# A mixture-of-experts kernel: fixed experts visited once, fewer doubled ranks, rows turned in pairs, row stores on another queue

**Profile.** How to read it: one execution, slowest core, us unless ns; L and a number is a source line. 1 busy time by engine, 2 the same in 40 slices (tenths; PEclk the granted TensorE clock), 3 DMA queues, 4 the chain that set the end, 5 groups by cost and what they waited for, 6 DMA issues and landing times. The chain is left out here.

```text
span 3869.0 us, 47824 instructions
## 1 busy us (share of the span) xinstructions
PE 3412.1 (88%) x18511; PEld 2201.0 (57%) x18511; DVE 1466.5 (38%) x2508; ACT 811.9 (21%) x1529; POOL 235.0 (6%) x337
## 2 busy tenths in 40 slices
PE   7998997799999598785999996987999899779997
PEld 4534766333333487563333334865887678468876
DVE  2026663200000523663000005545555584365554
ACT  2013652111111302642111111132110111121101
POOL 0000110111111100001111110000000000000000
PEclk9998999899999699997999997998999999889999
DMA  7086813589998324006899994212332164023321
GB/s 273 10 295 155 212 38 155 214 334 393 403 402 353 126 71 99 1 23 268 340 402 406 405 378 132 81 45 60 94 96 93 49 95 69 23 66 98 111 76 52
DMA packets 318812, 676.43 MB, mean 175 GB/s; under 512 B 52501, under 2 KB 240994, under 8 KB 263207
## 3 DMA queue, kind: packets, MB, share of 16 engines
q1 hardware_dynamic: 301836, 642.07, 48.3%
q0 software_dynamic: 16160, 31.50, 2.5%
q10 hardware_dynamic: 627, 0.24, 0.0%
HBM read 643.31 MB, written 52.95 MB: 180 GB/s over the span
## 5 line engine op out<-in xcount | busy, mean ns | idle before, releaser
L1953 DVE TENSOR_TENSOR moe0b_hidden<-moe0b_hidden,moe0b_wide_ps 64x512 f32<-64x512 f32 x43 | 29.7, 691 | 516.9 <-ACT moe0b_hidden L1950 516.9
L1938 PE MATMUL moe0b_wide_ps<-moe_raw,moe0b_feats 128*64 128x512 f32 x464 | 208.4, 598 | 9.4 <-DMA moe_raw<-in_moe_w_up 8.7
L1953 DVE TENSOR_TENSOR moe1b_hidden<-moe1b_hidden,moe1b_wide_ps 64x512 f32<-64x512 f32 x40 | 27.7, 692 | 494.3 <-ACT moe1b_hidden L1950 494.3
L1938 PE MATMUL moe1b_wide_ps<-moe_raw,moe1b_feats 128*64 128x512 f32 x440 | 201.1, 607 | 10.5 <-DMA moe_raw<-in_moe_w_up 9.8
L1939 PE MATMUL moe0b_wide_ps<-moe_raw,moe0b_feats 128*64 128x512 f32 x464 | 208.6, 599 | 0.0
L1939 PE MATMUL moe1b_wide_ps<-moe_raw,moe1b_feats 128*64 128x512 f32 x440 | 201.3, 607 | 0.0
L1938 PEld LDWEIGHTS moe0b_wide_ps<-moe_raw,moe0b_feats 128*64 128x64 f32 x464 | 61.3, 137 | 129.4 <-issue 127.0
L1938 PEld LDWEIGHTS moe1b_wide_ps<-moe_raw,moe1b_feats 128*64 128x64 f32 x440 | 58.9, 139 | 125.9 <-issue 123.4
L1945 PE MATMUL moe0b_result_ps<-moe_raw,moe0b_columns 128*64 128x512 f32 x272 | 124.0, 598 | 0.5 <-ACT moe0b_columns L2120 0.5
L1946 PE MATMUL moe0b_result_ps<-moe_raw,moe0b_columns 128*64 128x512 f32 x272 | 123.9, 598 | 0.0
L1945 PE MATMUL moe1b_result_ps<-moe_raw,moe1b_columns 128*64 128x512 f32 x232 | 105.9, 598 | 0.8 <-ACT moe1b_columns L2120 0.5
(11 more groups left out here) (708 smaller groups left out, 8709.2 us busy)
## 6 DMA issues: line engine op xcount, KB each, us to landing
moe_raw<-in_moe_w_down SPq DMA_DIRECT2D x96, 1024.0 KB, 28.1
moe_raw<-in_moe_w_gate SPq DMA_DIRECT2D x84, 1024.0 KB, 27.9
moe_raw<-in_moe_w_up SPq DMA_DIRECT2D x84, 1024.0 KB, 28.3
all_ahead<-in_ffn_w_up SPq DMA_DIRECT2D x88, 512.0 KB, 5.1
all_h<-in_moe_w_gate SPq DMA_DIRECT2D x28, 1024.0 KB, 27.2
all_h<-in_w_ada SPq DMA_DIRECT2D x20, 1024.0 KB, 5.0
all_h<-in_moe_w_up SPq DMA_DIRECT2D x20, 1024.0 KB, 28.7
ffn_down<-in_ffn_w_down SPq DMA_DIRECT2D x40, 512.0 KB, 3.6
```

The costliest lines, as they stand in the source:

```text
L1938: nc.tensor.matmul(wide_ps[n][LOW, :], feats[n][:, c, :], gate[:, at], start=c == 0, stop=c == DC - 1)
L1953: return nc.vector.tensor_tensor(hidden[n][HIGH, :], hidden[n][HIGH, :], wide_ps[n][HIGH, :], ALU.mult)
```

**Old kernel.**

| | before |
|---|---|
| time, median of 3 | 3866.51 us (3861.91 to 3869.08) |
| the profiled execution | 3870.87 us, its span 3869.0 us |
| TensorE busy | 3412.1 us, 88% |
| VectorE, ScalarE, GpSimd busy | 38%, 21%, 6% |
| mean granted clock of TensorE | 0.941 |
| DMA | 676.43 MB, mean 175 GB/s |
| gating products on VectorE, layer 0 and layer 1 (one for each block run) | 43 and 40 |
| turns of gathered rows on TensorE, layer 0 | 344 passes of 64x64, 47.1 us busy |
| turns of whole token tiles in routing | 16 passes of 128x128 in 2.0 us |
| DMA on the software queue, 704 to 712 and 712 to 735 us (gathers of the four visits to the fixed experts in layer 0) | 0.20 MB and 0.10 MB; a row is 4 KB |

**Computes.**

```python
def hier_moe(h, w_rg, b_rg, w_re, b_re, w_gate, w_up, w_down):     # h: tokens x 1024, 32 experts in 4 groups
    pg = softmax(h @ w_rg + b_rg)                                  # choose one group
    g_sel = argmax(pg); p_gsel = pg[g_sel]
    le_sel = (h @ w_re + b_re).reshape(n, 4, 8)[:, g_sel]          # then two of its 8 experts
    top_p, top_i = top_k(softmax(le_sel), 2)
    gate_w = p_gsel * top_p / sum(top_p)
    experts = g_sel * 8 + top_i
    # for each expert e, over the tokens x that chose it:
    #   y = (silu(x @ w_gate[e]) * (x @ w_up[e])) @ w_down[e]      # 1024 -> 512 -> 1024
    # output: for each token, the sum of its two y, weighted by gate_w
```

**Patch.**

- The plan: experts 0 and 1 are given the last two ranks in place of the first two, still come first in the list, and have one visit each instead of two. Ranks with two visits: 8 in layer 0 (before, 10 with the fixed two), 4 in layer 1 (before, 8 with the fixed two); the third visit of layer 0 stays, with the most loaded expert that isn't fixed. The list has 41 visits in place of 43, and 36 in place of 40.
- The rows of two visits are gathered into one buffer of 128 partitions and turned together by eight transposes at full width; one copy by ScalarE takes both.
- In routing, the stores of the token rows are issued by ScalarE, not by the sync engine; the exponential of the gap and the product for the ranks stand ahead of rows 4 and 5.

```diff
     e = np.arange(N_EXPERTS, dtype=np.float32)
-    k["tie"] = np.tile(N_EXPERTS - 1.0 - e + np.where(e < FIXED, (FIXED - e) * 65536.0, 0.0), (PART, 1))
+    k["tie"] = np.tile(N_EXPERTS - 1.0 - e - np.where(e < FIXED, (e + 1.0) * 65536.0, 0.0), (PART, 1))
 
...
-        self.doubles, self.third = (10, 1) if n_tok == TOK else (8, 0)
+        self.doubles, self.third = (8, 1) if n_tok == TOK else (4, 0)
         self.extra = (2 * n_tok - 2) // SLOTS
         self.main = N_EXPERTS + self.doubles + self.third
         self.blocks = self.main + self.extra
         self.most = -(-n_tok // SLOTS)
-        heavy, light = list(range(FIXED, self.doubles)), list(range(self.doubles, N_EXPERTS))
-        ranks = list(range(FIXED))
+        heavy, light = range(self.doubles), range(self.doubles, N_EXPERTS - FIXED)
+        ranks = list(range(N_EXPERTS - FIXED, N_EXPERTS))
+        share = [n * len(light) // (2 * len(heavy)) for n in range(2 * len(heavy) + 1)]
         for n, rank in enumerate(heavy):
-            ranks += light[(2 * n) * len(light) // (2 * len(heavy)):(2 * n + 1) * len(light) // (2 * len(heavy))]
-            ranks.append(rank)
-            ranks += light[(2 * n + 1) * len(light) // (2 * len(heavy)):(2 * n + 2) * len(light) // (2 * len(heavy))]
+            ranks += [*light[share[2 * n]:share[2 * n + 1]], rank, *light[share[2 * n + 1]:share[2 * n + 2]]]
         self.visits = []
         for rank in ranks:
-            self.visits.append(Visit(rank, 0, rank))
+            self.visits.append(Visit(rank, rank))
             if rank < self.doubles:
-                self.visits.append(Visit(rank, 1, N_EXPERTS + rank))
-            if self.third and rank == FIXED:
-                self.visits.append(Visit(rank, 2, N_EXPERTS + self.doubles))
+                self.visits.append(Visit(rank, N_EXPERTS + rank))
+            if self.third and rank == 0:
+                self.visits.append(Visit(rank, N_EXPERTS + self.doubles))
         self.count = len(self.visits)
         phases = []
         for s in range(self.count + 1):
@@ -1493,12 +1492,11 @@
                 phases += [("wide", s, h) for h in range(2)]
             if s:
                 phases += [("down", s - 1, j) for j in range(2)]
-        self.order, self.freed, self.done = [], {}, {}
+        self.order = [(rank, k) for rank in ranks for k in range(PIECES)]
+        self.freed, self.done = {}, {}
         for n, (what, s, part) in enumerate(phases):
             rank = self.visits[s].rank
             for k in ((2 * part, 2 * part + 1) if what == "wide" else (WIDE_PIECES + part,)):
-                if (rank, k) not in self.freed:
-                    self.order.append((rank, k))
                 self.freed[rank, k] = n + 1
...
@@ -1568,7 +1566,7 @@
             sp.dma_start(t[:], self.K[name]).then_inc(self.consts_in, 16)
         sp.dma_start(self.half_row[:], self.K["half_row"][:, 0:self.plan.blocks]).then_inc(self.consts_in, 16)
         for n in range(FIXED * PIECES):
-            self.weights.fetch(sp, n, self.plan.order[n][0])
+            self.weights.fetch(sp, n, self.plan.order[n][0] - N_EXPERTS + FIXED)
...
@@ -1583,7 +1581,8 @@
     NT = n_tok // PART
     plan = ExpertPlan(n_tok)
     EXTRA, BLOCKS, MAIN, N = plan.extra, plan.blocks, plan.main, plan.count
-    AHEAD = FIXED * PIECES
+    AHEAD, LAST = FIXED * PIECES, N_EXPERTS - FIXED
+    PAIRS = -(-N // 2)
...
         half_rows = sb("half_rows", [PART, BLOCKS], I32)
-        rows_in = [sb(f"rows_in{n}", [SLOTS, D]) for n in range(2)]
+        rows_in = [sb(f"rows_in{n}", [PART, D]) for n in range(2)]
         token_now = sb("token_now", [SLOTS, 1], I32)
...
 
-        def gather_visit(s):
-            at = plan.visits[s].number
-            gather(rows_in[s % 2][:], slot_token[0:SLOTS, at:at + 1], gathered[s % 2])
+        def gather_pair(m):
+
+            for s in visits_of(m):
+                at, rows = plan.visits[s].number, half(s)
+                gather(rows_in[m % 2][rows, :], slot_token[0:SLOTS, at:at + 1], gathered[m % 2])
+
+        def visits_of(m):
+            return range(2 * m, min(2 * m + 2, N))
+
+        def half(s):
+            return slice(s % 2 * SLOTS, (s % 2 + 1) * SLOTS)
+
+        def gathers_until(m):
+            return sum(len(visits_of(n)) for n in range(m % 2, m + 1, 2))
 
         def chosen_expert(rank):
 
-            return rank if rank < FIXED else nc.sync.value_load(order[rank:rank + 1, 0:1], min_val=0, max_val=N_EXPERTS - 1)
+            return rank - LAST if rank >= LAST else nc.sync.value_load(order[rank:rank + 1, 0:1], min_val=0, max_val=N_EXPERTS - 1)
 
         norm_stage(nc, P, f"ffn{l}", modulate_jobs(P, l, 1, spans), 0, ahead=inputs, squares_in=P.ahead)
...
 
                 @block.sync
                 def _(sp):
-                    for t in range(NT):
-                        sp.wait_ge(rows_act, t + 1)
-                        sp.dma_start(P.h_dram[t * PART:(t + 1) * PART, :], h_rows[:, t % ROWS]).then_inc(rows_out[t % ROWS], 16)
                     sp.wait_ge(order_ready, 1)
                     e, loaded = None, None
...
                         for c in range(DC):
                             last = nc.tensor.transpose(turned[t % 2][:, c * PART:(c + 1) * PART], P.h[:, c, at:at + PART], P.ident[:])
                         last.then_inc(turned_ready, 1)
+
+                    for t in range(ROWS):
+                        row(t)
                     pe.wait_ge(chosen_ready, 1)
                     pe.wait_ge(inputs.consts_in, inputs.n_consts)
 
                     nc.tensor.matmul(rank_ps, earlier[:], either[:], start=True, stop=True)
                     last = nc.tensor.matmul(count_ps, P.ones[:], either[:], start=True, stop=True)
                     last.then_inc(rank_ready, 1)
+                    for t in range(ROWS, NT):
+                        row(t)
                     for n in range(2 * NT):
                         j, t = divmod(n, NT)
...
                     pool.wait_ge(slots_taken, 1)
-                    gather_visit(0)
-                    gather_visit(1)
+                    gather_pair(0)
+                    gather_pair(1)
 
...
                         if t >= ROWS:
                             act.wait_ge(rows_out[t % ROWS], 16 * (t // ROWS))
                         nc.scalar.activation(h_rows[:, t % ROWS, :], turned[t % 2][:], ACT.Copy).then_inc(rows_act, 1)
+                        act.wait_ge(rows_act, t + 1)
+                        act.dma_start(P.h_dram[t * PART:(t + 1) * PART, :], h_rows[:, t % ROWS]).then_inc(rows_out[t % ROWS], 16)
 
...
                     act.wait_ge(group_ready, 1)
                     nc.scalar.activation(group_exp[:], group_exp[:], ACT.Exp).then_inc(group_expd, 1)
-                    for t in range(2, NT):
+                    for t in range(2, ROWS):
                         row(t)
                     act.wait_ge(gap_ready, 1)
                     nc.scalar.activation(gap[:], gap[:], ACT.Exp).then_inc(gap_expd, 1)
+                    for t in range(ROWS, NT):
+                        row(t)
 
...
                     for c in range(DC):
-                        last = nc.tensor.transpose(feats_ps[n][:, c, :], by_chunk[:, c, :], P.ident[LOW, LOW])
+                        last = nc.tensor.transpose(feats_ps[:, c, :], by_chunk[:, c, :], P.ident[:])
                     return last
...
 
-                def wide_half(n, gate, up, h):
+                def wide_half(n, x, gate, up, h):
                     for c in range(4 * h, 4 * h + 4):
                         at = slice((c % 4) * D_EXPERT, (c % 4 + 1) * D_EXPERT)
-                        nc.tensor.matmul(wide_ps[n][LOW, :], feats[n][:, c, :], gate[:, at], start=c == 0, stop=c == DC - 1)
-                        last = nc.tensor.matmul(wide_ps[n][HIGH, :], feats[n][:, c, :], up[:, at], start=c == 0, stop=c == DC - 1)
+                        nc.tensor.matmul(wide_ps[n][LOW, :], x[:, c, :], gate[:, at], start=c == 0, stop=c == DC - 1)
+                        last = nc.tensor.matmul(wide_ps[n][HIGH, :], x[:, c, :], up[:, at], start=c == 0, stop=c == DC - 1)
...
                                                      bounds_check=2 * BLOCKS * SLOTS - 1, oob_is_err=False).then_inc(stored[s % 2], 16)
 
                     extras = nc.gpsimd.value_load(n_extra[0:1, 0:1], min_val=0, max_val=EXTRA)
-                    for s in range(2, N + 2):
-                        if s < N:
-                            pool.wait_ge(feats_ready, s - 1)
-                            gather_visit(s)
-                        if s >= 3:
-                            store(s - 3)
+                    for s in range(N):
+                        m = s // 2 + 2
+                        if s % 2 == 0 and m < PAIRS:
+                            pool.wait_ge(feats_ready, m - 1)
+                            gather_pair(m)
+                        if s:
+                            store(s - 1)
                     store(N - 1)
 
```

(58 more changed lines are left out.)

**Effect.** Run time went down by 1.1%.

| | before | after |
|---|---|---|
| time, median of 4 runs each | 3866.53 us | 3823.76 us |
| span of the profiled execution | 3869.0 us | 3825.4 us |
| mean granted clock of TensorE | 0.941 | 0.933 |

The ratio is 0.9887, 95% interval 0.9868 to 0.9906: 1.1% faster, 43 us, about half of the 85 us that were forecast. No block went through the serial loop: VectorE's gating products number 41 and 36, as many as there are visits.

A forecast was written before the change was run, and what follows sets the result against it. Both expert stages were taken as held by TensorE and the DMA engines, almost level: 3866.5 - 48 (first layer, with its sooner start) - 37 (second layer) = 3781.5 us. Predicted 3781 us, 8 in 10 between 3764 and 3804.

The forecast's parts named there:

- the serial loop: End of expert stage: experts losing their second block with over 64 rows cost some 36 us each; none expected, four give 3925 us.
- A visit costs TensorE 12.2 us; an expert's weights take longer than one visit.: Both expert stages: a visit costs 12.2 us, an expert's pieces with rows about 16.2 us; doubled visits let weights catch up.
- sixteen passes and 2.0 us: Turning gathered rows: sixteen passes at full width cost 2.0 us a pair, against eight turns at 1.1 us a visit.
- The fixed experts' second visits, at the very start, leave the stream idle.: Start of both expert stages: visiting two fixed experts twice keeps the ring full while nothing streams; that DMA time is missing later.
- Layer 1: the stream ends 471 us behind the first freed slot and TensorE 5 us behind the stream; the weights keep 12 of the 49 us of dropped visits.: Second layer: DMA sets the end, 191 MB at 405 GB/s from about 1813 to 2284 us, plus 5; 37 us less.
- the 405 of the forecast: Weight stream in the expert stages: the rate in GB/s at which the prediction priced pieces and rows.
- Layer 0: 500 us of TensorE's work and 8 us of stalls; the stream, with 485 us, is level.: First layer: 41 visits, TensorE and DMA level, stalls added; start about 699, end about 1209 us, 48 us less.
- The wait of 11.7 us for the exponential goes; layer 0 starts at about 699 us, 10.6 us sooner.: Routing ahead of layer 0: VectorE's 11.7 us wait for the gap's exponential, behind row stores, goes; visits start about 699 us.
- the "under 1 us" of the forecast: Routing: row stores on ScalarE's queue cost it under 1 us and leave the weights' queue.
- Turning two blocks at once moves little.: Turning gathered rows for TensorE: joining two visits' turns changes little, 2.0 us a pair against 1.1 us a visit.

**Why the prediction was half right.**

The direction and the mechanism held; the size was twice too large, 85 us for 43. **The main cause of what was measured: the new list drops six visits, 73 us of TensorE's work, but in both layers the weight stream then sets the end, and much of that work had only filled time that the stream needs anyway.** The new list of visits alone, with its order of loads, took 3825.5 us in the kernel before against 3869.1, as much of a gain as the whole change brings. From the first turn of gathered rows to the end of the last down product (called the visits of a layer from here on) that kernel was 20.4 us shorter in layer 0, for 24.5 us of work dropped, and 19.8 us shorter in layer 1, for 49. With half of the down weights of layer 1 left out of the loads, the changed kernel's visits there were 54.8 us shorter than those of the kernel before with the same loads; with all of them loaded, 20.3 us.

- *A visit costs TensorE 12.2 us; an expert's weights take longer than one visit.* Right for the kernel before: 12.25 us. In the changed kernel a visit costs 11.7 us. The forecast gave the turning of a pair sixteen passes and 2.0 us; there are eight, and they took 1.16 us, against 1.10 us for a single visit before. So TensorE had 23 and 20 us less to do in the two layers than was forecast, and the stream took nearly all of it back: the visits were 3.3 and 0.5 us shorter than with the new list alone. That turning in pairs "moves little" came true for another reason than the one given. In layer 1 TensorE waited 52 us for weights where it had waited 18.
- *The fixed experts' second visits, at the very start, leave the stream idle.* Right in kind. With two doubled ranks more in layer 1 of the changed kernel, the visits there were only 3.7 us longer, not 24, and still 16.6 us shorter than before, so most of the gain there came with the fixed experts. In layer 0 only their second visits were dropped.
- *Layer 1: the stream ends 471 us behind the first freed slot and TensorE 5 us behind the stream; the weights keep 12 of the 49 us of dropped visits.* This is the step that failed, by 17.2 us: they kept 29. The forecast took the stream as never empty and as ending just before TensorE. Measured from the first turn, the first load went out at 8.8 us and not 5.3, the stream ran 477 us, and TensorE worked 12 us behind it. The change had also altered in what order pieces are fetched: expert by expert, no longer in order of use. The diff shows it in the line that builds the order, and I read past it. The sync engine waits in line, so it stood 11.5 us before a down piece's slot that was still in use, with free slots behind it, and the last wide piece now lands only two pieces before the end. With the order of use put back and all else as changed, the kernel took 3807.0 us, 17 us less. Its visits were 9.6 us shorter in layer 1 (stream 473 us, 7 us behind it) and 5.6 in layer 0: half of the two layers' miss. Of the 7.6 us left in layer 1 the first load, now at 9.3 us, is 4.0, the stream 1.9 and the end 1.7. The rate was 395 GB/s from 1785 to 2266 us with the hole in it, and 401 GB/s in order of use, near the 405 of the forecast.
- *Layer 0: 500 us of TensorE's work and 8 us of stalls; the stream, with 485 us, is level.* It failed too, by 13.7 us. TensorE's own work was only 480 us and it waited 29.5 us for weights, so the stream held this layer as well. The stream ran 496 us, at 387 to 392 GB/s from 750 to 950 us, and TensorE worked 18 us behind it. (The forecast's own terms, 699 + 500 + 8, make 1207 us and not its 1209.)
- *The wait of 11.7 us for the exponential goes; layer 0 starts at about 699 us, 10.6 us sooner.* Right for that part: put alone into the kernel before, the routing part brought 10.1 us of start in layer 0 and 10 us of the kernel's time (ratio 0.9975). ScalarE's stores cost more than the "under 1 us" of the forecast: six issues of 0.33 to 0.37 us in layer 0. In layer 1, where no rows stand behind the exponential, the routing part cost 1.2 us of start.
- *Turning two blocks at once moves little.* At the start it took back part of the gain. From the load of a constant ahead of routing to the first turn, the kernel before with only the routing part of the change took 59.7 and 53.1 us in the two layers, the changed kernel 63.8 and 56.1: 4.1 and 3.0 us later. GpSimd issues four gathers, not two, before routing can end, and most likely the first turn waits for that. Kernel after, layer 0 (start, us, engine):

```profile
691.36 1.14 POOL L1607 DMA_INDIRECT moe_rows_in<-h_rows,moe_slot_token  x1 [3.00 <-DVE moe_half_rows L1919]
692.81 0.95 POOL L1607 DMA_INDIRECT moe_rows_in<-h_rows,moe_slot_token  x1 [0.30 <-issue]
694.07 0.93 POOL L1607 DMA_INDIRECT moe_rows_in<-h_rows,moe_slot_token  x1 [0.30 <-issue]
695.30 0.94 POOL L1607 DMA_INDIRECT moe_rows_in<-h_rows,moe_slot_token  x1 [0.30 <-issue]
700.30 0.34 SPq L1530 DMA_DIRECT2D moe_late<-in_moe_w_down  x1
700.46 1.97 PE L1942 MATMUL moe0b_feats_ps<-all_ident,moe_rows_in 128*128 128x128 f32 x8 [10.69 <-PEq L1632]
```

  From the first gather to the first turn are 9.1 us, before they were 5.2; in layer 1 10.7 and 9.2. That the sync engine goes on at the same moment as TensorE points to the end of the stage as what both waited for. This is argued and not shown: a kernel with two gathers ahead was not run.
- *No blocks in the serial loop.* Right, 41 and 36 gating products.

The account: forecast 10.6 us of starts, measured 6.0 - 4.2 = 1.8; forecast 37.4 and 37.5 us of visits, measured 23.7 and 20.3; the code outside took 2.2 us more. The first three misses are 8.8, 13.7 and 17.2 us.

On the rate, the Trainium skill (DMA: Bandwidth & Descriptors, Specifications) gives a fabric ceiling of 435 GB/s and a share of about 358 GB/s of HBM for a core. The measured 387 to 417 GB/s at a full share lie between the two: above the share, on a chip where one core ran, and at 0.89 to 0.96 of the ceiling.

On ScalarE's queue, the same page (Issuing engines are not separate DMA queues) says that transfers started by different engines run on the same 16 DMA engines, and that a second issuer saves only the time of issuing. The trace doesn't contradict it: the 10.1 us of the routing part answer to the wait of 11.7 us for the exponential, down to 1.4. A kernel that moves the stores and leaves the exponential where it was has not been run, so what the queue does by itself stays open.

**What to carry to other kernels.**

Where two resources run level, price the work that you drop at what the other one leaves of it: here four visits of 12.2 us each brought 20 us, and two of them 4, and turns that cost TensorE 20 us less brought 3 us or less. Of a prefetch ring, read two things besides its rate: in what order its slots come free against the order in which pieces are fetched, and how many pieces behind the last one needed early the stream ends; 17 us lay in that order alone. When a change regroups work, look at what now stands in line at the start of the stage.

**What the runs showed of the hardware that wasn't expected.**

A wait of a few microseconds for weights can cost TensorE's clock too. The first products behind a 2.55 us wait near the end of layer 1, kernel after (start, us, engine):

```profile
2261.29 1.08 PE L1954 MATMUL moe1b_wide_ps<-moe_raw,moe1b_feats 128*64 128x512 f32 x1 [2.55 <-DMA moe_raw<-in_moe_w_up]
...
2263.02 1.06 PE L1954 MATMUL moe1b_wide_ps<-moe_raw,moe1b_feats 128*64 128x512 f32 x1
...
2264.69 0.59 PE L1954 MATMUL moe1b_wide_ps<-moe_raw,moe1b_feats 128*64 128x512 f32 x1
```

Four such products come 0.86 us apart and not 0.43, the lower of the two clock levels (1.2 GHz for 2.4), and the granted clock of 2260 to 2270 us is 0.83. That is 1.7 us on the tail, where nothing hides it; over 1850 to 2250 us the granted clock was 0.95 to 0.98, where the stream sets the pace anyway. Not every wait does it: from 850 to 950 us TensorE stood idle for 7 us and the granted clock was 1.00.
